# Attention units of a hybrid encoder layer: which PSUM bank stream units are turned in, where the first branch product stands, and the order of ScalarE's work per chunk

**Profile.** How to read it: one execution, slowest core, us unless ns; L and a number is a source line. 1 busy time by engine, 2 the same in 40 slices (tenths; PEclk the granted TensorE clock), 3 DMA queues, 4 the chain that set the end, 5 groups by cost and what they waited for, 6 DMA issues and landing times.

```text
span 879.0 us, 13751 instructions
## 1 busy us (share of the span) xinstructions
PE 857.5 (98%) x5317; PEld 775.4 (88%) x5317; DVE 567.6 (65%) x934; ACT 402.6 (46%) x815; POOL 37.0 (4%) x56
## 2 busy tenths in 40 slices
PE   8999999999999989999999999999999999999997
PEld 6888999988667769998899999999999998888886
DVE  6448799947845775554789777777777774433224
ACT  6213454436545664434775544545454552333112
POOL 0300000060510000000000000000000000000000
PEclk9999999999999999999999999999999999999999
DMA  6513154469340005539231333223322335222203
GB/s 259 167 47 95 48 156 133 145 204 197 64 106 1 1 1 155 182 102 333 92 97 49 96 97 91 71 80 97 97 78 71 93 121 215 80 88 73 72 25 120
DMA packets 117873, 94.47 MB, mean 107 GB/s; under 512 B 25376, under 2 KB 101168, under 8 KB 117664
## 3 DMA queue, kind: packets, MB, share of 16 engines
q1 hardware_dynamic: 115648, 89.73, 34.0%
q0 software_dynamic: 896, 1.92, 0.7%
q10 hardware_dynamic: 1264, 1.94, 0.6%
HBM read 81.43 MB, written 12.40 MB: 107 GB/s over the span
## 4 chain that ended last, share of the span: by engine, by line
PE 87%; DVE 6%; ACT 4%; issue 1%; DMA 1%; SPq 0%; DVEq 0%; ACTq 0%
PE ps L1354 25%; PE ps L1355 25%; PE ps L1356 25%; PE ps L1557 2%; PE ps L1568 1%; PE ps L1606 1%; PE ps L1529 1%; PE ps L1600 1%; PE ps L1652 1%; ACT probs L1066 1%; DVE sc_lo L2389 1%; DVE nm_c L2094 1%; DMA raw<-in_w_in 1%; DVE x_t L1879 1%; PE ps L1750 1%
## 5 line engine op out<-in xcount | busy, mean ns | idle before, releaser
L1865 DVE TENSOR_TENSOR wlo<-raw,whi 128x1024 fp32r<-128x1024 f32 x42 | 51.2, 1224 | 115.8 <-ACT whi L929 108.5
L929 ACT ACTIVATE whi<-raw 128x1024 fp32r<-128x1024 f32 x42 | 44.3, 1059 | 159.5 <-PE ps L1356 159.5
L1210 ACT ACTIVATE t_hi<-wd 128x512 fp32r<-128x512 f32 x84 | 52.8, 629 | 60.3 <-DVE wd L2368 55.9
L1354 PE MATMUL ps<-sc_hi,t_lo 128*128 128x320 f32 x252 | 77.9, 309 | 1.0 <-DVE t_lo L2314 1.0
L1356 PE MATMUL ps<-sc_hi,t_hi 128*128 128x320 f32 x252 | 77.8, 309 | 0.0
L1355 PE MATMUL ps<-sc_lo,t_hi 128*128 128x320 f32 x252 | 77.8, 309 | 0.0
L1354 PE MATMUL ps<-whi,gu_lo 128*128 128x512 f32 x190 | 74.0, 390 | 0.1
L1355 PE MATMUL ps<-wlo,gu_hi 128*128 128x512 f32 x190 | 73.9, 389 | 0.0
L1356 PE MATMUL ps<-whi,gu_hi 128*128 128x512 f32 x190 | 73.9, 389 | 0.0
L2314 DVE TENSOR_TENSOR t_lo<-wd,t_hi 128x512 fp32r<-128x512 f32 x84 | 57.6, 686 | 2.0
L1355 PE MATMUL ps<-h_lo,b_hi 128*128 128x320 f32 x168 | 51.8, 308 | 0.0
(11 more groups left out here) (333 smaller groups left out, 2405.9 us busy)
## 6 DMA issues: line engine op xcount, KB each, us to landing
raw<-in_w_gate_up SPq DMA_DIRECT2D x44, 512.0 KB, 3.8
raw<-in_w_down SPq DMA_DIRECT2D x22, 512.0 KB, 3.7
raw<-in_w_in SPq DMA_DIRECT2D x16, 512.0 KB, 4.0
raw<-in_w_in SPq DMA_DIRECT2D x12, 480.0 KB, 5.1
gates_scratch<-g_out SPq DMA_DIRECT2D x16, 320.0 KB, 2.3
gate_r<-gates_scratch SPq DMA_DIRECT2D x8, 640.0 KB, 4.1
raw<-in_w_branch SPq DMA_DIRECT2D x8, 512.0 KB, 5.6
raw<-in_w_out SPq DMA_DIRECT2D x8, 512.0 KB, 6.3
```

The costliest lines, as they stand in the source:

```text
L929: act.activation(whi[:, r % 2, :] if to is None else to, raw[:, r, :], ACT.Copy).then_inc(w_hi, 1)
L1210: act.activation(op_parts(kind, p)[0][:], op_source(kind, p), ACT.Copy).then_inc(op_hi_rdy, 1)
L1354: pe.matmul(out, left[1], right[0], start=first, stop=False, skip_group_check=not own_group)
L1865: dve.tensor_tensor(lo[:, place, :], raw[:, r, :], hi[:, place, :].bitcast(F32), ALU.subtract).then_inc(w_lo, 1)
```

**Starting point.**

- median of 3 runs: 881.26 us (881.1 to 881.27)
- the profiled execution's own time: 880.88 us, span 879.0 us
- TensorE (PE): busy 857.5 us, 98%
- VectorE (DVE): busy 567.6 us, 65%
- ScalarE (ACT): busy 402.6 us, 46%
- chain that ended last: PE 87%, DVE 6%, ACT 4%
- granted TensorE clock: 1.0

**Computes.**

```python
h = rmsnorm(x, g_pre_mix)
q_mla, ckv, kpe, q_swa, k_swa, v_swa, gates = mixer_inputs(h, pos, w_in, ...)
# prompt: 512 frames, chunk-causal latent attention, 8 heads; window attention over 3 chunks of 64 frames
o_mla = mla_prompt(q_mla, ckv, kpe, w_ukv)
o_swa = swa_prompt(q_swa, k_swa, v_swa, sinks)
# streams: 8 x 16 frames, each over 128 cached frames and its own 16 (KEYS = 144)
o_mla = softmax(q @ [cache, new] * MLA_SCALE) @ values
o_swa = sink_softmax(q @ [cache, new] * SWA_SCALE, sinks) @ values
proj = einsum('btnc,ncd->btnd', stack([o_mla, o_swa]), w_branch)
x = x + rmsnorm(sum(gates * proj) @ w_out, g_post_mix)
x = x + rmsnorm((silu(gate) * up) @ w_down, g_post_ffn)
```

**Modification.** Scores of stream units take two halves of one bank, those of `("mla_p", 1)` take bank 3. The turned probabilities of `mla_s` units 0 to 2 go to bank 3 and those of `swa_s` to bank 1, where all of them used bank 4 or 5. The first branch product is split by halves of the rows: the first half runs in bank 2 among the last three units, the second between the last turns and outputs. In the gate products ScalarE prepares the last operand one step later. In the chunk stage ScalarE does its jobs and the copy of the turned chunk before the exponentials. VectorE's turnings (`wuk_turn`, `cache_turn`) are spread otherwise, those of the caches one chunk later. TensorE's wait for the last chunk's output stands in front of the first `outputs`, no longer ahead of the units.

```diff
--- before.py
+++ after.py
@@ -180,7 +180,9 @@
 def score_place(u, c):
 
     kind, a, _ = UNITS[u]
-    return (score_bank(u), c * 2 * P) if kind == "mla_p" and a < 2 else (score_bank(u) + c, 0)
+    if (kind, a) == ("mla_p", 1):
+        return 3, c * 2 * P
+    return (score_bank(u), c * 2 * P) if kind != "mla_p" or a == 0 else (score_bank(u) + c, 0)
 
 
 def unit_width(u):
@@ -197,12 +199,17 @@
 
 def turn_banks(u):
 
-    return (4, 5) if unit_width(u) > 2 * P else (4 + u % 2,)
+    kind, a, _ = UNITS[u]
+    if unit_width(u) > 2 * P:
+        return (4, 5)
+    if kind == "mla_s" and a < 3:
+        return (3,)
+    return (1,) if kind == "swa_s" else (4 + u % 2,)
 
 
 def turned_at(u, c):
 
-    return (4 + c, 0) if unit_width(u) > 2 * P else (4 + u % 2, c * unit_width(u))
+    return (4 + c, 0) if unit_width(u) > 2 * P else (turn_banks(u)[0], c * unit_width(u))
 
 
 def turned_before(u):
@@ -1043,8 +1050,10 @@
                 gate_split_hi(m)
             for n in range(NG):
                 gate_read(n)
-                if n + LEAD + 1 < NG:
+                if n + LEAD + 1 < NG - 1:
                     gate_split_hi(n + LEAD + 1)
+                elif n + LEAD == NG - 1:
+                    gate_split_hi(NG - 1)
                 if 1 <= n <= 2 * TILES:
                     z_square(n - 1)
                 elif n == 2 * TILES + 1:
@@ -1145,11 +1154,11 @@
                                ps[:, 6, 0:256].rearrange("p (j n) -> p j n", j=4), ACT.Copy).then_inc(co_hi, 1)
 
             for c in range(NCH):
-                chunk_exps(c)
                 for j in chunk_jobs(c, 0):
                     job(j)
                 if c:
                     chunk_pt(c - 1)
+                chunk_exps(c)
                 for j in chunk_jobs(c, 1):
                     job(j)
                 if c:
@@ -1670,8 +1679,6 @@
             chunk_values(NCH - 1)
 
 
-            pe.wait_ge(co_hi, NCH)
-            pe.wait_ge(co_lo, NCH)
             pe.wait_ge(cache_turned, 8)
             pe.wait_ge(cache_in, 16 * 2)
             for j in range(len(JOBS) - 6, len(JOBS) - 1):
@@ -1694,30 +1701,41 @@
                                             w_uv[:, ct, h + c, :], olat[:, ct, h + c, :], start=(ct == 0), stop=(ct == 1))
                 ins.then_inc(lv_done, 1)
 
-            def first_branch(k0, k1):
-
-                wide(0, os_hi, os_lo, (2, 3), k0, k1, 4, 4)
+            def first_branch(n, k0, k1):
+
+                rows = slice(n * HALF, (n + 1) * HALF)
+                for k in range(k0, k1):
+                    w = slice((4 + k) * P, (5 + k) * P)
+                    mm3(ps[:, 2 + n, 0:HALF], (whi[:, 0, w], wlo[:, 0, w]), (os_hi[:, k, rows], os_lo[:, k, rows]),
+                        k == 0, k == 3)
 
             for i in range(NU):
                 if i == 1:
                     job_emptied(pe, len(JOBS) - 1)
                 scores(i)
+                if i == NU - 3:
+                    pe.wait_ge(w_lo, BRC + 1)
+                if i >= NU - 3:
+                    first_branch(0, i - NU + 3, i - NU + 4)
                 if i >= 2:
                     turn(i - 2)
+                if i == 3:
+                    pe.wait_ge(co_hi, NCH)
+                    pe.wait_ge(co_lo, NCH)
                 if i >= 3:
                     outputs(i - 3)
-            pe.wait_ge(w_lo, BRC + 1)
+            first_branch(0, 3, 4)
             pe.wait_ge(o_lo, lo_groups(ENDED.index(("swa_s", 0)) + 1))
             pe.wait_ge(s_exp, 2 * NU - 2)
-            first_branch(0, 1)
             turn(NU - 2)
             outputs(NU - 3)
             latent_values()
             turn(NU - 1)
+            first_branch(1, 0, 1)
             outputs(NU - 2)
-            first_branch(1, 2)
+            first_branch(1, 1, 2)
             outputs(NU - 1)
-            first_branch(2, 4)
+            first_branch(1, 2, 4)
 
             for m in range(8):
                 b = 4 * (m % 2)
@@ -2085,7 +2103,7 @@
 
             def row_max(u):
 
-                nk, b0 = unit_keys(u), score_bank(u)
+                nk, b0 = unit_keys(u), score_place(u, 0)[0]
                 col = 2 * (u % 4)
                 dve.wait_ge(s_full, u + 1)
                 both = ps[:, b0:b0 + 2, 0:nk]
@@ -2249,14 +2267,13 @@
                 for j in chunk_jobs(c, 0):
                     job(j)
                 chunk_normalise(c)
-                if c in (0, 1):
-                    wuk_turn(2 * c)
-                    wuk_turn(2 * c + 1)
+                for n in {0: (0,), 1: (1, 2), 2: (3,)}.get(c, ()):
+                    wuk_turn(n)
                 for j in chunk_jobs(c, 1):
                     job(j)
-                if c in (3, 4, 5, 6):
-                    cache_turn(2 * c - 6)
-                    cache_turn(2 * c - 5)
+                if c >= 4:
+                    cache_turn(2 * c - 8)
+                    cache_turn(2 * c - 7)
                 if c:
                     chunk_out(c - 1)
             for j in range(len(JOBS) - len(BEHIND), len(JOBS)):
```

**Predicted.** TensorE was taken to bound the kernel nearly throughout (busy 98%). Four removed waits sum to 4.9 us, less 0.8 net lost in the chunk stage: gain 4.1 us, so 877.2 us, range 874.8 to 880.2.

**Effect.** Run time stayed within half a per cent, down by 0.19%.

The changed kernel takes 879.40 us (median of 18 runs, 879.18 to 880.07) against 881.12 us before (18 runs): ratio 0.9981, interval 0.9973 to 0.9988. It is faster by 1.7 us, where 4.1 us were forecast. Between sessions the median of the kernel before varied from 881.08 to 881.31 us; differences of 0.2 us between runs of different sessions say nothing. The profiled execution has a span of 877.7 us against 879.0.

The account below looks back on a forecast made before the run.

Parts of the forecast that it names:

- within 0.2%: Whole kernel: class of outcome with the time within 0.2%, chance 0.13, beside faster 0.82 and slower 0.05.
- Gate products: Transition out of the gate products: TensorE's one wait for ScalarE's read of a partial sum goes, 1.2 us.
- Banks for the stream units: Turns of stream units: own bank removes four waits for ScalarE's copy, 2.3 us, some coming back; 1.7 counted.
- Slices of the branch product among the last units: Last prompt units' turns: three slices fill 1.4 us of waits for VectorE's normalising; 1.0 us gained.
- The first scores' wait for the last chunk's output copy: First unit scores: TensorE's wait for that copy, moved three units later, goes; 1.0 us gained.
- The chunk stage: Chunks, copy before exponentials: 1.6 us of copy waits go, 2.4 us of new waits come; net 0.8 lost.
- the last turn's wait: End of the chunk stage: 0.5 us of new waiting before the last turn, part of the 2.4.
- The rival's way: Chunk loop: delayed exponentials cost about 1 us in each of eight chunks, 8 against 4; about 883.5 us; slower 0.05.
- the 6.4 us: Chunk stage: TensorE's time per chunk, against about 6.8 us until turn, copy and exponentials end.

**Why the prediction was right in direction and too large in size.**

The main cause of the small gain is ScalarE's new order in the chunk stage. With the exponentials put ahead of the copies again, and all else of the change kept, the kernel takes 874.72 us, 4.7 less than the changed kernel's 879.40. With the new order as the only change, the kernel before goes from 881.31 to 884.29 us. Without the reordering the change is a gain of 6.6 us (881.31 to 874.72), of which this one reordering takes back most. By the forecast's own classes, the measured gain of 0.19% falls just inside "within 0.2%", which had a chance of 0.13.

- **Gate products, forecast 1.2 us.** Right: the wait of 1.2 us is gone. From the first products with `whi` and `h_lo` (at 9.62 and 9.50 us) to the turns behind the gate products it is 184.95 us before and 183.75 in the changed kernel, 1.2 less; the other 0.1 us by which the turns start earlier arose ahead of those products. No run takes this edit away alone.
- **Banks for the stream units, forecast 1.7 of 2.3 us.** Too small: with the turned probabilities back in the shared banks the kernel takes 881.75 us, and the unit stage is 2.3 us longer. In the list of waits the forecast holds: 0.4 of 2.3 us stayed at the turns, 0.6 came at the outputs, and 0.4 of another short wait went, together 1.7. The other 0.6 us lie in TensorE's recorded busy time of the unit stage, 69.3 us against 69.9 with the banks put back, for the same 590 matmuls. As a matmul's end is modelled, short waits can stand in it.
- **Slices of the branch product among the last units, forecast 1.0 us.** Wrong. With the product put back the kernel takes 879.50 us against 879.40, and the unit stage is 0.13 us longer. Three waits for normalising of 0.85, 0.36 and 0.22 us became one of 1.30. The reading is that these waits belong to a chain on VectorE and ScalarE that does not end sooner when TensorE has something to do, and that the slices were taken from places ahead of a later wait of it.
- **The first scores' wait for the last chunk's output copy, forecast 1.0 us.** The wait of 0.99 us is gone, and no new one stands at the first outputs, where it was moved. This is read from the trace; no run takes it away alone.
- **The chunk stage, forecast 0.8 us lost.** This step failed. It became 3.0 us longer. The forecast had 2.4 us of new waits against 1.6 us of removed ones, and 4.4 us came. Scores waited 2.2 us for exponentials in five chunks, 0.2 of it there before, where 0.3 to 0.5 in four or five chunks, about 1.9, had been expected: that part was sized nearly right. Turns waited 2.2 us for normalising, where 0.5 had been expected, in two waits. The last one was 0.99. The other, 1.20, was not thought of at all: the later exponentials moved a normalising behind the start of a GpSimd copy of 3.59 us, and it took 3.78 us in place of 0.96. With the two copies of GpSimd held back until normalising is done, the kernel takes 877.40 us, 2.0 less than the changed one, and the chunk stage is 1.8 us shorter.
- **How the misses add up.** The gain fell 2.4 us short of the 4.1 forecast. The chunk stage lost 2.2 us more than forecast, 1.8 to 2.0 of them by the collision; the branch slices brought 0.9 less than forecast, the banks 0.6 more, and 0.1 came from the earlier start. That the kernel without the collision, 877.40 us, comes so near to the forecast 877.2 is in part luck: the slices, the banks and the last turn's wait missed by amounts that nearly cancel.
- **A gain credited to the wrong edit.** The forecast let the new order remove the 1.6 us for which TensorE waited for the copies of turned chunks. The order does remove them. But with ScalarE's old order and the new turnings on VectorE no such wait is left either, and the chunk stage with the step to the units is 53.46 us, against 56.13 before (with the 0.99 us of the wait for the output copy) and 58.12 with the new order. The timelines show why: before, the maximum ahead of the exponentials stood behind two turnings each time, of 1.29 us together in one chunk and 1.30 in the other, and the copies stood behind those exponentials. With the new order in place the turnings bring nothing: put back, the kernel takes 879.39 us. That the turnings alone free the copies in the kernel before is concluded from these runs, not run.
- **The rival's way.** The forecast's strongest way to the other side was that the delayed exponentials cost about 1 us in each of eight chunks. The mechanism is at work, in five chunks and with 0.9 us at most. With the order as the only change the kernel was 3.0 us slower than before; the gains elsewhere held the total on the faster side. The rival's price does not follow from its own terms: 8 us lost against 4 us gained gives about 885.3 us, not 883.5. And the 6.4 us that the forecast took for a chunk on TensorE held for one chunk (6.39); from the scores of one chunk to those of the next the kernel before took 3.7 to 7.7 us.

Not separated by a run: how the 2.7 us that the order costs without the collision (877.40 against 874.72) divide. The waits in which the two runs differ are 1.5 us of scores for exponentials (1.7 against 0.2) and 1.0 us of the last turn, 2.5 together, but no run took one of them away alone.

**What to carry to other kernels.**

When a copy that another engine waits for stands behind other work, ask first why that work is late: here, as the runs are read, turnings of 1.30 us moved to other chunks on VectorE freed the copies, while swapping copy and exponentials on ScalarE put 1.6 us of exponentials behind a turn of TensorE, on the way to the next scores. Filling a wait with work from elsewhere brought 0.1 us here, as a later wait grew from 0.22 to 1.30 us; sum the waits along the stretch before and after. And when an instruction on VectorE with two SBUF inputs moves in time, look at what GpSimd copies there.

**What the runs showed of the hardware.**

Normalising (VectorE, `TENSOR_TENSOR` with both inputs in SBUF, 128x768, 0.96 us by itself) stood still while a GpSimd copy that had started first ran, and its record shows the wait as busy time. In the four cases of two runs it ended 0.81 or 0.82 us behind the copy's end: 236.99 behind 236.18 and 243.06 behind 242.25 in the changed kernel, 238.53 behind 237.71 and 244.60 behind 243.79 with the new order alone. The second one of the changed kernel, from the timelines of GpSimd and VectorE:

```profile
241.21 1.04 POOL L910 COPY q_Ts<-q_T 128x1024 f32<-128x1024 f32 x1 [5.04 <-issue]
```

```profile
241.53 1.53 DVE L2234 TENSOR_TENSOR probs_s<-probs_s,inv_c 128x768 f32<-128x768 f32 x1
```

Other pairs did not hold each other up. Before, normalising at 232.48 ran its 0.96 us beside a GpSimd memset (232.25 to 233.20), and VectorE's block transposes, with one SBUF input, took the usual 1.30 us beside the copy of 3.63:

```profile
233.35 1.30 DVE L2245 STREAM_TRANSPOSE ckv_Ta<-ckv_blk 128x512 f32<-128x512 f32 x2
```

In the changed kernel with the exponentials put first again, the maximum, with its input in PSUM, took 0.95 us at 232.26 while GpSimd's copy ran from 231.20 to 234.79.

The other direction shows too, and smaller. In the changed kernel GpSimd's two copies of 128x128 started at 227.35 beside a normalising that ran to 227.68, 0.33 us of overlap, and took 0.71 us; before, with no normalising beside them, they took 0.52. The next copy started 0.66 and 0.47 us after them, so the 0.19 us are not a matter of their records alone:

```profile
226.72 0.96 DVE L2234 TENSOR_TENSOR probs_s<-probs_s,inv_c 128x768 f32<-128x768 f32 x1
```

```profile
227.35 0.71 POOL L890 COPY ckv_Ta<-ckv_T 128x128 f32<-128x128 f32 x2
```

```profile
228.21 0.52 POOL L883 COPY ckv_Ta<-ckv_T 128x128 f32<-128x128 f32 x2
```

VectorE's busy time in the page is 570.3 us in the changed kernel and 566.9 with GpSimd's copies held back, for the same 934 instructions. The difference of 3.4 us is that of the two collisions, 2.82 and 0.57. So busy time that rose at an equal count of instructions was the sign.
